# Strassen sums and last products moved from GpSimd to VectorE, the pool map folded into the output weights, and the mixer's steps reordered

**Trace summary.** One profiled execution on the slowest core, in us unless ns is written; L12 is line 12 of the kernel. 1 busy time (PEld: TensorE's weight loads), 2 busy tenths in 40 slices (PEclk: granted clock), 3 DMA queues, 4 the chain that ended last, 5 costly groups with the idle time before them and its releaser, 6 DMA issues.

```text
span 1288.4 us, 24531 instructions; the slowest of 8 cores (1269.6 to 1288.4 us)
## 1 busy us (share of the span) xinstructions
PE 1144.7 (89%) x6378; PEld 599.5 (47%) x6378; DVE 834.3 (65%) x1158; ACT 362.1 (28%) x781; POOL 653.0 (51%) x731
## 2 busy tenths in 40 slices
PE   6778988998979899979999878889899989797997
PEld 5333433443444444556676643334344435344443
DVE  4658777655666765556576545876765656766747
ACT  4312222212222222324454432222212122222213
POOL 3748484635555655324333435665756345746512
PEclk8889998999989999989999888999999989898999
DMA  8666576654653542981121249362535353536223
GB/s 202 116 116 110 96 122 116 89 92 62 83 83 54 96 71 51 142 140 26 26 50 26 61 66 139 58 99 46 102 50 99 50 98 68 97 66 115 50 50 148
DMA packets 91804, 110.61 MB, mean 86 GB/s; under 512 B 49184, under 2 KB 49440, under 8 KB 91680
## 3 DMA queue, kind: packets, MB, share of 16 engines
q0 software_dynamic: 39264, 75.64, 37.2%
q1 hardware_dynamic: 52272, 33.21, 10.6%
q10 hardware_dynamic: 144, 0.20, 0.0%
HBM read 163.36 MB, written 10.03 MB: 135 GB/s over the span
## 4 chain that ended last, share of the span: by engine, by line
PE 72%; issue 8%; DVE 8%; DMA 6%; POOL 4%; ACT 1%; DVEq 0%; SPq 0%; POOLq 0%; ACTq 0%
PE ps L1460 31%; PE ps L1521 23%; PE ps L1543 5%; PE ps L1420 4%; PE ps L1495 4%; PE ps L1585 3%; DMA wts<-ffn_up 2%; PE ps L1561 2%; DVE wts L1248 2%; DVE hp L1202 2%; DMA wts<-ffn_down 1%; POOL scr L1000 1%; DMA ncp<-tx 1%; DVE xres L1286 1%; POOL wts L985 1%
## 5 line engine op out<-in xcount | busy, mean ns | idle before, releaser
L1521 PE MATMUL ps<-wts,at 128*128 128x512 bf16 x1408 | 336.8, 380 | 15.0 <-DVE xres L1286 15.0
L1460 PE MATMUL ps<-hT,wts 128*128 128x512 bf16 x1248 | 310.6, 392 | 20.2 <-DVE scr L1265 13.7
L1286 DVE SCALAR_TENSOR_TENSOR xres<-ps,xres 128x512 f32<-128x512 f32 x270 | 182.6, 687 | 132.9 <-PE ps L1521 132.2
L985 POOL TENSOR_TENSOR wts<-wts 128x512 bf16<-128x512 bf16 x197 | 238.9, 1235 | 4.4 <-DMA wts<-ffn_gate 4.4
L1460 PE MATMUL ps<-tx,wts 128*128 128x512 bf16 x936 | 228.1, 386 | 8.9 <-DVE at L1274 8.9
L1521 PEld LDWEIGHTS ps<-wts,at 128*128 128x128 bf16 x1408 | 137.1, 98 | 181.3 <-issue 20.1
L1460 PEld LDWEIGHTS ps<-hT,wts 128*128 128x128 bf16 x1248 | 124.4, 100 | 176.6 <-issue 41.6
L1248 DVE TENSOR_TENSOR wts<-wts 128x512 bf16<-128x512 bf16 x197 | 178.6, 952 | 18.1 <-DMA wts<-ffn_up 18.1
L971 POOL TENSOR_TENSOR scr<-scr 128x512 f32<-128x512 f32 x78 | 102.0, 1308 | 145.3 <-ACT scr L1073 144.7
L1265 DVE TENSOR_TENSOR scr<-scr,ps 128x512 f32<-128x512 f32 x156 | 107.1, 687 | 100.2 <-PE ps L1460 98.8
L1460 PEld LDWEIGHTS ps<-tx,wts 128*128 128x128 bf16 x936 | 92.7, 99 | 125.0 <-issue 19.7
(11 more groups left out here) (86 smaller groups left out, 983.8 us busy)
## 6 DMA issues: line engine op xcount, KB each, us to landing
wts<-ffn_down POOLq DMA_DIRECT2D x44, 512.0 KB, 9.6
wts<-ffn_gate POOLq DMA_DIRECT2D x43, 512.0 KB, 6.2
wts<-ffn_up POOLq DMA_DIRECT2D x43, 512.0 KB, 6.1
xres<-xp SPq DMA_DIRECT2D x16, 512.0 KB, 6.3
yp<-xres SPq DMA_DIRECT2D x16, 512.0 KB, 2.8
wts<-w_in POOLq DMA_DIRECT2D x3, 768.0 KB, 9.3
wts<-w_out POOLq DMA_DIRECT2D x1, 2048.0 KB, 21.4
gbc<-norm_ffn SPq DMA_DIRECT2D x2, 512.0 KB, 10.4
```

Source lines behind the costliest of these rows:

```text
L985: e.tensor_tensor(out=blkw(u.P, 0, o), in0=blkw(u.P, 0, a), in1=blkw(u.P, 0, b), op=op).then_inc(p_wc, 1)
L1286: e.scalar_tensor_tensor(out=xs_, in0=ps[bank_of[u]][:, 0:512], scalar=0.5, in1=xs_, op0=ALU.mult, op1=ALU.add).then_inc(v_res, 1)
L1460: ins = e.matmul(ps[bank][:, :], lhsT=blkw(u.P, u.mat, W_OF[u.m])[:, 128 * k:128 * (k + 1)], rhs=rhs_of(h, u.m)[:, k, :], start=(u.m in (3 ...
L1521: ins = e.matmul(ps[bank_of[u]][:, 0:n], lhsT=a, rhs=wd(P)[:, j, c0:c0 + n], start=(k == 0), stop=(k == len(mm) - 1))
```

**Starting point.**

| what | before |
|---|---|
| median of 3 runs | 1302.88 us (1285.78 to 1305.4) |
| the profiled execution | 1290.14 us |
| its span on the slowest core (core 4) | 1288.4 us |
| spans of the 8 cores | 1269.6 to 1288.4 us |
| granted TensorE clock, by core | 0.952 to 0.959 |
| TensorE busy | 1144.7 us, 89% |
| VectorE busy | 834.3 us, 65% |
| GpSimd busy | 653.0 us, 51% |
| ScalarE busy | 362.1 us, 28% |
| chain that ended last | PE 72%, DVE 8%, issue 8%, DMA 6%, POOL 4% |

**Reference program.**

```python
x = x + 0.5 * swiglu(rmsnorm(x, norm_ffn1), ffn1_gate, ffn1_up, ffn1_down)   # 1024 -> 2816 -> 1024
proj = rmsnorm(x, norm_mix) @ w_in                   # gb, gc, u, p: 512 columns each
conv_out = dwconv3_causal(gc * u)                    # 3 taps, per channel, with 2 rows of history
y_conv = gb * conv_out
# per group g of 128 channels: trailing mean over w = 2, 4, 8, 16 positions, minus the token
d = wsum / min(pos + 1, w) - p
y_pool = concat(d @ pool_w[g]) * pool_scale
x = x + concat([y_conv, y_pool]) @ w_out
x = x + 0.5 * swiglu(rmsnorm(x, norm_ffn2), ffn2_gate, ffn2_up, ffn2_down)
return rmsnorm(x, norm_final), new_conv_state, new_pool_state
```

**Patch.** In the Strassen pairs the add of products 3 and 4 (new unit `VW`) is done by VectorE, with product 3 read from PSUM and no longer copied by ScalarE; the last subtraction of `mat` 1 writes its result back to PSUM, and VectorE multiplies from there. VectorE now makes the weight sums of `mat` 0 and GpSimd those of `mat` 1, and they stand at other places of the order. In the mixer the pool map and its scale are multiplied into the pool half of `w_out` once (new unit `FO`, 8 products), so that `PM` and `MP` go; the trailing sums, formerly doubling adds on GpSimd, become one running sum (`tensor_tensor_scan`) per channel group on VectorE; the convolution uses six half-bank PSUM places in place of four; and the output projection of the last group stands among the first steps of the second SwiGLU layer (`last_out`). The diff, cut to its core:

```diff
         put((PR, P, 0, 4), (PR, P, 0, 3))
         dn()
-        put((PR, P, 0, 1))
+        put((PR, P, 0, 1), (VW, P, 0))
         dn()
         put(*self.tail)
-        sum_of(0, 5, 2)
         dn()
         put((PR, P, 0, 5), (VV, P, 0))
         put(*self.load(P + 2, "g"))
-        sum_of(1, 5, 2, 1)
         if P == 21:
             put((LM, "i0"), (LM, "i1"))
+        sum_of(0, 5, 2, 1)
         dn()
         put((PR, P, 0, 2))
+        sum_of(0, 7, 6)
         put(*steps[1:])
         if h % 2 and P % NPAIR == 1:
             put((TC, h, 5))
         dn()
         put((PR, P, 1, 4), (PR, P, 1, 3))
         dn()
-        sum_of(0, 1, 7, 6)
-        put((PR, P, 1, 1))
+        put((PR, P, 1, 1), (VW, P, 1))
         dn()
         put((PR, P, 0, 6), (PR, P, 0, 7), (VC, P, 0, 22), (VC, P, 0, 11))
+        put(*self.load(P + 2, "u"))
+        sum_of(1, 5, 2, 1, 7, 6)
         dn()
         put((PR, P, 1, 5), (VV, P, 1))
-        put(*self.load(P + 2, "u"))
-        sum_of(1, 7, 6)
         put(*steps[:1])
         dn()
         put((PR, P, 1, 2), (MU, P, 12), (MU, P, 21))
...
-        gu = [(GU, P, jj, tok + 512 * k, 512) for k in range(2) for jj in range(2)]
+        gu = [(GU, P, jj, tok + 512 * k, 512, k * (1 - jj)) for k in range(2) for jj in range(2)]
         tail, self.tail = self.tail, []
-        d = [downs[2 * k:2 * k + 2] for k in range(4)]
+        d = [downs[3 * k:3 * k + 3] for k in range(4)]
         w = [[(WC, P + 1, mat, k) for mat in range(2)] for k in (5, 2, 1, 7, 6)]
-        if P:
+        if h == 2:
+            self.add(gu[0], gu[1], (TC, h, 2), (TC, h, 4), gu[2], (TC, h, 1), *w[0], *w[1], gu[3])
+            self.add(*self.load(P + 2, "g"), *self.load(P + 2, "u"))
+            self.last_out()
+            self.add((TC, h, 3), (TC, h, 0), *w[2], *w[3], *w[4])
...
-                    at = (1, 1, 1, 1, 1, 1, 1, 1, 9, 0, 0)
+                    at = (1, 1, 1, 1, 0, 2, 1, 1, 9, 0, 0)
...
-                elif type(u) is PR and u.m == 3:
-                    q = plan.seq_of[u.P, u.mat]
-                    s3, s4 = scratch(u.P, u.mat)
-                    e.wait_ge(a_copy, 2 * q + 2)
-                    e.tensor_tensor(out=s3, in0=s3, in1=s4, op=ALU.add).then_inc(p_w, 1)
-                elif type(u) is VC and u.mat == 1:
-                    S = plan.seq_of[u.P, 1] // 2
-                    k = 2 * S + (1 if u.x == 22 else 2)
-                    j, t0 = (1, 512) if u.x == 22 else (0, 0)
-                    e.wait_ge(a_s11, k)
-                    e.wait_ge(v_c, 2 * (2 * S + 1) + (1 if u.x == 22 else 2))
-                    e.tensor_tensor(out=aT[:, u.P % 4, j, t0:t0 + 512], in0=scratch(u.P, 0)[u.x == 22],
-                                    in1=scratch(u.P, 1)[u.x == 22], op=ALU.mult).then_inc(p_mc, 1)
...
-                elif type(u) is WC and u.mat == 0:
...
+                elif type(u) is WC and u.mat == 1:
...
-                    e.tensor_tensor(out=blkw(u.P, 0, o), in0=blkw(u.P, 0, a), in1=blkw(u.P, 0, b),
...
+                    e.tensor_tensor(out=blkw(u.P, 1, o), in0=blkw(u.P, 1, a), in1=blkw(u.P, 1, b),
                                     op=op).then_inc(p_wc, 1)
...
+                elif type(u) is WC and u.mat == 0:
                     a, b, op, o = W_SUM[u.k]
...
-                        e.wait_ge(v_wc, WC_NO[u.P, 1, 2 if u.k == 6 else 5])
-                    e.tensor_tensor(out=blkw(u.P, 1, o), in0=blkw(u.P, 1, a), in1=blkw(u.P, 1, b),
+                        e.wait_ge(v_wc, WC_NO[u.P, 0, 2 if u.k == 6 else 5])
+                    e.tensor_tensor(out=blkw(u.P, 0, o), in0=blkw(u.P, 0, a), in1=blkw(u.P, 0, b),
                                     op=op).then_inc(v_wc, 1)
+                elif type(u) is VW:
+                    q = plan.seq_of[u.P, u.mat]
+                    s3, s4 = scratch(u.P, u.mat)
+                    e.wait_ge(a_copy, q + 1)
+                    e.wait_ge(s_prod, products[u.P, u.mat, 3])
+                    if u.mat == 0 and q >= 4:
+                        e.wait_ge(v_mc, q - 2)
+                    elif u.mat == 1 and q >= 2:
+                        e.wait_ge(v_c, 2 * q - 2)
+                    if u.P in (23, 24):
+                        e.wait_ge(q_st[3], 16)
+                    e.tensor_tensor(out=s3, in0=s4, in1=ps[2 * u.mat][:, :], op=ALU.add).then_inc(v_w, 1)
                 elif type(u) is VV:
                     q = plan.seq_of[u.P, u.mat]
                     s3 = scratch(u.P, u.mat)[0]
-                    e.wait_ge(p_w, q + 1)
+                    e.wait_ge(v_w, q + 1)
                     e.wait_ge(s_prod, products[u.P, u.mat, 1])
                     e.tensor_tensor(out=s3, in0=s3, in1=ps[4][:, :], op=ALU.add).then_inc(v_v, 1)
...
                 elif type(u) is VC:
...
+                    bank = ps[2 * u.mat + (u.x == 22)]
+                    if u.mat == 0:
+                        e.tensor_tensor(out=s4 if u.x == 22 else s3, in0=s3, in1=bank[:, :],
+                                        op=ALU.subtract).then_inc(v_c, 1)
+                    else:
+                        S = q // 2
+                        j, t0 = (1, 512) if u.x == 22 else (0, 0)
+                        e.tensor_tensor(out=bank[:, :], in0=s3, in1=bank[:, :], op=ALU.subtract).then_inc(v_c, 1)
+                        e.wait_ge(v_c, k)
+                        e.wait_ge(a_s11, 2 * S + (1 if u.x == 22 else 2))
+                        e.tensor_tensor(out=aT[:, u.P % 4, j, t0:t0 + 512], in0=scratch(u.P, 0)[u.x == 22],
+                                        in1=bank[:, :], op=ALU.mult).then_inc(v_mc, 1)
...
+                    else:
+                        run = wsum[:, u.g % 2, u.gi, :]
+                        e.tensor_tensor_scan(out=run, data0=pext[:, u.gi, H:H + T], data1=pext[:, u.gi, H - w:H + T - w],
+                                             initial=0.0 if first else wsum[:, 1 - u.g % 2, u.gi, 255:256], op0=ALU.add,
+                                             op1=ALU.subtract).then_inc(v_sum, 1)
+                        fin = v3(run, S)
+                    scans += 1
+                    e.wait_ge(v_sum, scans)
+                    out = mixT[:, mixbase[u.g] % 2, 4 + u.gi, 0:N]
+                    if mixbase[u.g] >= 2:
+                        e.wait_ge(s_out, plan.wo_of[MIX_ORDER[mixbase[u.g] - 2]])
+                    ins = e.scalar_tensor_tensor(out=v3(out, S), in0=fin, scalar=1.0 / w,
                                                  in1=pe_[:, :, H:H + T], op0=ALU.mult, op1=ALU.subtract)
                     if first:
                         ins.then_inc(v_init, 1)
...
-                elif type(u) is PM:
-                    sample, tok0, N, S, T, H = geom(u.g)
-                    if u.n == 0:
-                        e.wait_ge(q_pool, 16)
-                    e.wait_ge(v_mean, dt_no[u.g, 2 * u.pr + 1] + 1)
-                    e.wait_ge(a_pext, 4 * mixbase[u.g] + 2 * u.pr + 2)
-                    for gi in (2 * u.pr, 2 * u.pr + 1):
-                        c0 = (gi % 2) * 256
-                        ins = e.matmul(ps[PB[u.pr]][:, c0:c0 + N], lhsT=poolw[:, gi, :], rhs=dT[:, gi, 0:N], start=True,
-                                       stop=True)
-                    ins.then_inc(s_map, 1)
+                elif type(u) is FO:
+                    e.wait_ge(q_mixf, 16 + 16 * (u.gi // 2))
+                    e.wait_ge(a_scale, u.gi + 1)
+                    e.wait_ge(v_res, DN1)
+                    if u.n >= 2:
+                        e.wait_ge(a_fold, u.n - 1)
+                    e.matmul(ps[5 + u.n % 2][:, :], lhsT=poolw[:, u.gi, :],
+                             rhs=cell("o", 4 + u.gi)[:, 512 * u.dh:512 * (u.dh + 1)], start=True,
+                             stop=True).then_inc(s_fold, 1)
```

More of the change, by code:

```diff
@@ L300, in half @@
                     self.add((LM, "early"))
+                if P == 21:
+                    self.add((LM, "o4"))
         self.pending = self.downs(h, BLOCKS[-1])
@@ L337, in finish @@
     def finish(self):
-        gu = [(GU, 43, jj, 1024 + 512 * k, 512) for k in range(2) for jj in range(2)]
+        gu = [(GU, 43, jj, 1024 + 512 * k, 512, k * (1 - jj)) for k in range(2) for jj in range(2)]
         blk = tuple(33 + p for p in BLOCKS[-1])
@@ L393, in pool_copy, with history @@
     def pool_copy(self, g, pr):
+        k = MIX_ORDER.index(g)
+        if k:
+            self.history(MIX_ORDER[k - 1], pr)
         self.units.append(PX(self.pw_of[g, pr], g, pr))
+    def history(self, g, pr):
+        for gi in (2 * pr, 2 * pr + 1):
+            self.units.append(HI(self.dt_of[g, gi], g, gi))
     def mean(self, g, gi):
         n = self.num(DT)
[L398 to L406, removed]
+        self.dt_of[g, gi] = n
+        self.units.append(DT(n, g, gi))
     def out(self, g, ti, dh):
@@ L420, in mixer @@
             final = k == len(MIX_ORDER) - 1
[L421 to L424, removed]
             if k:
+                if final:
+                    self.pool_in(g, 0)
+                    self.pool_copy(g, 0)
```

(64 more changed lines are left out.)

230 lines of the change are left out of this document (100 added, 130 removed).

**After the run.** New time over old: 0.9215, so faster.

The changed kernel took 1191.8 us (median of 4 runs, 1188.85 to 1214.99) against 1295.45 us before (median of 4): a ratio of 0.9215, with a 95% interval of 0.9106 to 0.9325. The forecast was 1257 us.

What follows compares the result with a forecast made beforehand. The prediction took TensorE to bound the kernel, busy 1144.7 of 1288.4 us, with gains in its waits. Terms of -13 - 6 - 22 + 8 = -33 us from the profiled 1290 us gave 1257 us, range 1230 to 1292.

Steps and rivals of the forecast that it cites:

- The charge: Strassen pairs: 156 more VectorE operations of about 687 ns, 107 us, mostly beside the products, add 8 us of new waits.
- The wait for the up weights: Strassen pairs: VectorE waits 18.1 us for up weights before its weight sums, holding up its later work; TensorE pays.
- The largest term: Strassen pairs: GpSimd taking the up sums and an add straight from PSUM save some 22 us of TensorE's waits.
- 37.5 us of TensorE's waits: Strassen pairs: TensorE's waits of 28.6 and 8.9 us for a late VectorE, of which some 22 us should go.
- The mixer's term: Mixer: two savings, 13 us from the pool map's products vanishing and about 6 us at the mixer's end.
- 13 of waits for the map: Mixer: pool map products waiting 7.0 and 6.1 us for the means vanish; output projection needs means a group later: -13 us.
- 6 at the mixer's end: End of mixer: last output projection placed among the next layer's first products, about -6 us.
- The strongest way to the slower side: VectorE, near 940 us busy, falls behind, costing 1.5 us in each of 39 pairs: about 1330 us; slower by over 2%: 0.10.

**Why the direction was right and the size three times too small.**

The time fell from 1295.45 to 1191.8 us (ratio 0.9215, 0.9106 to 0.9325), where 1257 us was forecast with a range of 1230 to 1292. The spans below are means over undisturbed cores, 1278 us before and 1184 us after: 94 us are to be accounted for.

**The main cause** is that GpSimd was taken out of VectorE's way in the Strassen pairs. With the weight sums and the two operations (the add of products 3 and 4, and the last product) given back to GpSimd as before, and all the rest left changed, the kernel took 1264 us: 80 of the 94 us are this, and 14 are the mixer and the other moves. Of the 80, the two operations, moved to VectorE, are worth 50 to 56 us (1234 us with them alone put back, 1208 us with them alone as changed; what they are worth depends on where GpSimd's add stands, as will be seen), and the weight sums, which no longer run on both engines at once, 24 to 30 us (from the same two runs: 1208 to 1184, and 1264 to 1234).

**GpSimd can cost VectorE time in two ways.** One is at SBUF. A VectorE weight sum takes 418 ns when GpSimd is not computing and took a mean of 1526 ns beside it before; the longest took 5407 ns. With GpSimd's up sums moved beside VectorE's gate sums, and nothing else touched, the changed kernel went from 1184 to 1245 us. Extra GpSimd sums that nobody waits for cost 12 us, extra fills of a like busy time 2.5 us, so it is reading that matters, and not a full queue. The Trainium skill says of the reading in "SBUF — State Buffer", Who interferes with whom: "A DVE instruction with two SBUF inputs contends with a GpSimd instruction that reads SBUF" (DVE is VectorE), and one with at most one SBUF input, outside the modes that use both ports, does not. The trace agrees: residual adds, with one input in PSUM, take 684 ns alone and 687 ns beside GpSimd. The other way is the queue: where GpSimd kept the two operations and made the up sums in a row, VectorE waited 53.7 us for the adds, and the kernel took 1234 us.

**In the kernel before it was the first way.** There VectorE waited only 8.2 us for GpSimd's adds, and TensorE's table of waits has none at GpSimd, while the time above the lone durations was 105 us for weight sums and 32 us for norm products. The queue would have come in its place: with the weight sums alone changed, in the kernel before, the sums fell to 568 to 584 ns, but VectorE waited 53 to 57 us for the adds, which now stood behind the up sums, and the span fell by 15 us only. So the change needed both parts. How the 80 us divide between the two ways was not measured.

**The step that failed: durations were taken as fixed.** The forecast put the Strassen pairs at 14 us: 22 us of TensorE's waits to be had, less 8 us of new waits charged for 107 us of new VectorE operations at 687 ns each. They were worth 80 us. The charge was near: the new operations took 53.2 + 53.7 = 106.9 us, and TensorE waits 6.5 us for the new add. What the sum put at nothing, without a reason, is that VectorE's other operations would become shorter once GpSimd no longer reads beside them: the weight sums gave back 178.6 - 77.3 = 101.3 us and the norm products 97.3 - 65.9 = 31.4 us, so VectorE's busy time fell from 834.3 to 815.6 us, where some 940 was forecast. The hint stood in the page before: a mean of 952 ns for 512 bf16 elements with two SBUF inputs is more than the 687 ns of 512 fp32 elements out of PSUM.

**The wait for the up weights was the wrong reason.** The forecast said that VectorE's 18.1 us at those loads made TensorE wait, and that much of this would go. VectorE's wait at loads stayed: it is 17.7 us for the gate weights now. Yet the 28.6 us that TensorE waited in front of the sample products went, to 2.4 us. Nor does the time go with VectorE's wait at loads: it was 6.2 us with the up sums moved beside the gate sums, where the kernel took 1254 us, and 17.7 us in the changed kernel, with 1192. So the direction is in part luck. The largest term, 22 us, was to come from these loads and from a shorter add in place of GpSimd's of 1308 ns; the loads were not the cause, and VectorE had waited only 8.2 us for that add.

**Too few waits were counted.** 37.5 us of TensorE's waits were put down to the Strassen pairs and 22 of them as to be had. All listed waits are 134.9 us before, 115.8 of them ended by VectorE, and 57.8 us after, 48.9 of them by VectorE. That the waits at different lines (sample products, residual banks, next products) are one thing, a late VectorE, is a reading of these tables and no run of its own. TensorE's idle time fell by 74 us, and its busy time by 27 with the mean clock going from 0.952 to 0.981: one pass of 1369 products took 245.9 us at 0.96 before, and the same pass, with one product more, 240.6 us at 1.00.

**The mixer's term was near.** It was put at 19 us (13 of waits for the map, 6 at the mixer's end); with the Strassen part put back, what remains is 14 us, some 12 of them in the mixer and the pass behind it (together 441 to 446 us by core, against 453 to 459 before). No run has the map, the running sum and the moved output projection apart, so the 13 and the 6 are not shown singly.

**The strongest way to the slower side**, VectorE near 940 us busy and falling behind in each pair, 1330 us, did not come in the changed kernel. Runs in which VectorE did fall behind have it beside or behind GpSimd, and less far: 1245 us with the up sums beside the gate sums, and 1306 us, slower than before, with the whole Strassen part put back and the add behind three of GpSimd's sums.

**What to carry to other kernels.**

Before VectorE's durations are added up, the minimum and the mean of one form should be compared: where the mean is double the minimum, as with 952 ns against 410 here, some of it can be waiting that the page counts as busy, and the operations on GpSimd at the same time are the first place to look. Work shared by VectorE and GpSimd is then best kept apart in time, or given to VectorE with one input in PSUM, which took no longer beside GpSimd here (684 and 687 ns). A short operation that VectorE waits for should not stand behind a batch of long ones in GpSimd's queue: the place of one add per pair was worth 42 us here, though VectorE's wait for the add itself grew by only 9.5 us there, and its weight sums and norm products, longer beside GpSimd, by 47.

**What the runs showed of the hardware that was not expected.**

- A VectorE operation can stand through several GpSimd operations, not only the one under way: one sum took 4.84 us while GpSimd did three sums, a DMA issue and an add, and in another run a sum that started during the second of five GpSimd sums in a row (5.60 us) ended only when all five were over, after 4.43 us. The Trainium skill's page "SBUF — State Buffer" (Summary: rules for kernel authors) has the one that issues second block until the first finishes; in the traces it lasts longer than one instruction.
- GpSimd hardly pays for it: its sums took 1235 ns before and 1183 ns after, where VectorE's went from 952 to 450 ns.
- A running sum over 256 fp32 elements (with two SBUF inputs) took VectorE 738 ns, more than the 688 ns of a product of 512 elements with one input in PSUM.
